# A hybrid decoder layer on eight cores: from the first gate unit on, the low parts of the weight units are made on VectorE instead of GpSimd

## The edit

The units from `ga` 0 on are called late. For a late unit GpSimd does nothing, and VectorE makes the whole `w_lo` in one instruction of 1024 columns, at the place of `split(k)` in its own walk of the list. A second semaphore carries the signal, and TensorE waits on it for late units.

```diff
+def late(k):
+
+    return k >= UNIT["ga", 0]
...
-        w_ready = sig("w_ready", UNITS)
+        w_ready = sig("w_ready", UNITS[:UNIT["ga", 0]])
+        w_ready_late = sig("w_ready_late", UNITS[UNIT["ga", 0]:])
...
                 if kind == "split":
 
                     k, = args
+                    if late(k):
+                        continue
                     s = k % RING
                     pool.wait_ge(w_hi_done.sem, w_hi_done.at(*UNITS[k]))
...
             for stage in SCHEDULE:
                 kind, args = stage[0], stage[1:]
-                if kind == "wdt":
+                if kind == "split":
+
+                    k, = args
+                    if not late(k):
+                        continue
+                    s = k % RING
+                    dve.wait_ge(w_hi_done.sem, w_hi_done.at(*UNITS[k]))
+                    dve.tensor_tensor(w_lo[s][:], w_raw[s][:], w_hi[s][:].bitcast(F32), ALU.subtract)\
+                        .then_inc(w_ready_late.sem, 1)
+                elif kind == "wdt":
...
             def unit(stage, n):
-                pe.wait_ge(w_ready.sem, w_ready.at(*stage))
+                ready = w_ready_late if late(UNIT[stage]) else w_ready
+                pe.wait_ge(ready.sem, ready.at(*stage))
                 return unit_parts(stage, n)
```

## What the kernel has to compute

```python
h = rms_norm(x, norm_g[i])
proj = h @ w_in[i]
z, xbc, dt_raw, u, z_pool, g_a, g_b = jnp.split(proj, split_idx, axis=-1)
...
y_a = ssd_chunked(x_ssm, dt, a_neg, b_ssm, c_ssm)      # chunked scan, then gate by silu(z), group norm
...
y_b = causal_multiscale_pool(u, pool_mix_w[i], pool_mix_b[i], pool_scale[i]) * jax.nn.silu(z_pool)
merged = jax.nn.sigmoid(g_a) * (y_a @ w_branch_a[i]) + jax.nn.sigmoid(g_b) * (y_b @ w_branch_b[i])
x = x + merged @ w_out[i]
gate = jax.nn.sigmoid(rms_norm(x, ple_norm_g[i]) @ w_ple_gate[i])
x = x + gate * (p[i] @ w_ple_up[i])
...
return rms_norm(x, final_g)
```

## Where the time went without the edit

| | |
|---|---|
| median of 3 | 912.39 us (912.23 to 913.96) |
| profiled execution | 912.78 us, span 911.0 us on its slowest core |
| TensorE matmul busy | 863.5 us (95%) |
| VectorE busy | 653.1 us (72%) |
| ScalarE busy | 514.1 us (56%) |
| GpSimd busy | 627.1 us (69%), of it 578.9 us for `w_lo` |
| chain that ended last | PE 81%, DVE 5%, ACT 3%, POOL 3% |

### Its profile

How to read it: one execution, slowest core, us unless ns; L and a number is a source line. 1 busy time by engine, 2 the same in 40 slices (tenths; PEclk the granted TensorE clock), 3 DMA queues, 4 the chain that set the end, 5 groups by cost and what they waited for, 6 DMA issues and landing times.

```text
span 911.0 us, 13226 instructions; the slowest of 8 cores (904.7 to 911.0 us)
## 1 busy us (share of the span) xinstructions
PE 863.5 (95%) x4732; PEld 738.1 (81%) x4732; DVE 653.1 (72%) x1074; ACT 514.1 (56%) x771; POOL 627.1 (69%) x758
## 2 busy tenths in 40 slices
PE   5899999999999999999799799989989998999994
PEld 3678888888888888888688789978888988999883
DVE  4769989879979879979598768668856834422127
ACT  6576656765656765556465464545456445454473
POOL 2547864647854657845457759857876977899994
PEclk9999999999999999999999899999999999999998
DMA  8532325522234622212623253543442344665551
GB/s 262 180 103 70 92 75 157 171 84 72 91 88 143 184 71 88 81 64 70 181 86 116 93 151 116 151 125 116 154 135 85 116 139 139 204 224 172 183 178 47
DMA packets 39377, 115.21 MB, mean 126 GB/s; under 512 B 3568, under 2 KB 12176, under 8 KB 39312
## 3 DMA queue, kind: packets, MB, share of 16 engines
q1 hardware_dynamic: 28640, 102.79, 36.2%
q10 hardware_dynamic: 10672, 11.57, 4.7%
HBM read 113.27 MB, written 1.08 MB: 126 GB/s over the span
## 4 chain that ended last, share of the span: by engine, by line
PE 81%; DVE 5%; ACT 3%; POOL 3%; issue 3%; DMA 2%; ACTq 1%; SPq 0%; DVEq 0%
PE bank L1370 24%; PE bank L1372 23%; PE bank L1371 23%; PE bank L1509 4%; POOL w_lo L690 3%; PE bank L1570 1%; PE bank L1543 1%; DMA xin<-in_x 1%; DVE sg L1343 1%; ACTq L868 1%; DMA xrows<-in_x 1%; PE bank L1463 1%; PE bank L1464 1%; PE bank L1561 1%; ACT w_hi L735 1%
## 5 line engine op out<-in xcount | busy, mean ns | idle before, releaser
L690 POOL TENSOR_TENSOR w_lo<-w_raw,w_hi 128x256 fp32r<-128x256 f32 x696 | 578.9, 865 | 241.4 <-ACT w_hi L735 241.0
L1370 PE MATMUL bank<-h_hi,w_hi 128*128 128x512 f32 (+2 forms) x920 | 337.6, 367 | 2.8 <-ACT ubuf L912 0.8
L1372 PE MATMUL bank<-h_hi,w_lo 128*128 128x512 f32 (+2 forms) x920 | 329.5, 358 | 0.0
L1371 PE MATMUL bank<-h_lo,w_hi 128*128 128x512 f32 (+2 forms) x920 | 329.0, 358 | 0.0
L735 ACT ACTIVATE w_hi<-w_raw 128x1024 fp32r<-128x1024 f32 x174 | 183.1, 1055 | 76.2 <-DMA w_raw<-in_units 61.9
L1370 PEld LDWEIGHTS bank<-h_hi,w_hi 128*128 128x128 f32 x920 | 174.9, 190 | 27.9 <-issue 1.6
L1372 PEld LDWEIGHTS bank<-h_hi,w_lo 128*128 128x128 f32 x920 | 174.4, 190 | 26.0
L1371 PEld LDWEIGHTS bank<-h_lo,w_hi 128*128 128x128 f32 x920 | 174.9, 190 | 22.6
L1130 DVE SCALAR_TENSOR_TENSOR conv_out<-cbuf,par,conv_out 128x512 f32<-128x512 f32 x160 | 140.9, 881 | 38.0 <-ACT conv_out L824 31.8
L830 ACT ACTIVATE conv_out<-conv_out,par 128x512 f32<-128x512 f32 x80 | 57.8, 723 | 108.4 <-DVE conv_out L1134 108.0
L1134 DVE SCALAR_TENSOR_TENSOR conv_out<-cbuf,par,conv_out 128x512 f32<-128x512 f32 x80 | 86.5, 1081 | 0.7
(11 more groups left out here) (234 smaller groups left out, 1234.4 us busy)
## 6 DMA issues: line engine op xcount, KB each, us to landing
w_raw<-in_units SPq DMA_DIRECT2D x174, 512.0 KB, 3.8
xch<-in_x_channels SPq DMA_DIRECT2D x12, 512.0 KB, 8.8
xrows<-in_x ACTq DMA_DIRECT2D x12, 512.0 KB, 5.4
m<-acs_scratch ACTq DMA_DIRECT2D x8, 512.0 KB, 9.3
xin<-in_x SPq DMA_DIRECT2D x4, 512.0 KB, 7.4
mx_raw<-in_w_mix ACTq DMA_DIRECT2D x4, 256.0 KB, 4.0
x<-in_x SPq DMA_DIRECT2D x1, 1024.0 KB, 8.0
out<-y_out SPq DMA_DIRECT2D x2, 512.0 KB, 2.9
```

What stands on the lines that cost most here:

```text
L690: last = pool.tensor_tensor(w_lo[s][:, part], w_raw[s][:, part], w_hi[s][:, part].bitcast(F32), ALU.subtract)
L1370: pe.matmul(dst, lh, rh, start=start, stop=False)
L1371: pe.matmul(dst, lh, rl, start=False, stop=False)
L1372: return pe.matmul(dst, ll, rh, start=False, stop=stop)
```

## Expected

It took GpSimd, making the low parts, as narrowly the limit in the stretch the change touches. Gains of 3.3, 1.2 and 2.4 us sum to 6.9, less 0.5 leaves about 6.4: 906.0 us, range 903.0 to 909.5.

## On the chip

Run time went down by 0.77%.

The changed kernel takes 905.8 us (median of 5, 904.15 to 906.47) against 912.99 us for the kernel before beside it, a ratio of 0.9923 with a 95% interval of 0.9909 to 0.9938: 0.8% faster, about 7 us. The profiled execution spans 904.7 us on its slowest core, against 911.0 us.

What follows compares the result with a forecast made beforehand.

Steps and rivals of the forecast that it cites:

- TensorE is paced by GpSimd between the a units and the wo units: Late stretch: GpSimd's low parts take 2.95 us a unit against TensorE's 2.88; removing this loss gains 3.3 us.
- The wait at the last gate unit: At the end TensorE waits again for a low part from GpSimd; removing the wait gains about 1.2 us.
- VectorE is held while GpSimd works: At the end: a held product makes the last product start 3.3 us after TensorE; unheld about 0.9, gaining 2.4 us.
- VectorE's in-order waits around pooling and mix: Last pooling and mix: splits wait for high parts, low parts perhaps 1 us later, half returned; 0.5 us taken off.

Runs made afterwards that it cites:

- run 13: Not a follow-up run: the verb in "had run 13 to 28 pieces", the length of a GpSimd train at its undisturbed distance of 0.70 us.
- run 15: Not a follow-up run: the verb in "had run 15 such pieces", the length of the GpSimd train that two products met.

## Review

### Why the prediction was right

It gave 906.0 us and 905.8 was measured. Of its four terms two held in size, one was too high on the slowest core only, and one had about the right size for a wrong reason. The gain was 6.4 us by the prediction, 6.3 between the spans of the slowest cores and about 7 by the medians. That the time came out within 0.2 us is luck: single executions of the changed kernel range from 904.15 to 906.47 us, and a gain of 0.64 us that the sum did not have made up for part of what was missed.

The main cause: with GpSimd making the low parts, TensorE starved in the late stretch, and VectorE was shut out behind GpSimd's trains of instructions; with VectorE making them both end. In the traces of the slowest core 3.19 us came from between the second wb unit and the first wo unit (57.91 to 54.72 us), 0.64 from the wo units, 0.75 from the up and gate units, and 2.50 from the end, where the last product starts 0.80 instead of 3.30 us after TensorE. Against it stand 0.79 us lost around the last pooling.

- **TensorE is paced by GpSimd between the a units and the wo units, 3.3 us.** Right, 3.19 us. Three units took 9.01 us and now take 8.64, which is 72 matmuls at 0.12 us. With GpSimd keeping all low parts but those of the eight gate units the stretch stayed at 57.91 us. The prediction took GpSimd's 2.95 us for a unit as its pace; undisturbed its pieces were 0.70 us apart, 2.79 us for a unit, and the rest lay under VectorE instructions with both inputs in SBUF. So by estimate GpSimd would have kept ahead of TensorE's 2.88 us without them, which no run shows by itself. With no low parts made at all this stretch takes the same 54.72 us, so VectorE's 1.23 us for a unit are hidden completely. The wo units gave another 0.64 us that the sum did not have.
- **The wait at the last gate unit, 1.2 us.** Too high for the slowest core: the wait fell from 1.09 to 0.47 us, as VectorE makes that low part behind two products and two sums of its own, and the stage from the first up unit on became 0.75 us shorter. On the seven other cores of the same execution the wait is gone, and that stage is 28.43 to 28.66 us instead of 29.97 to 30.05, so there the term was rather too low.
- **VectorE is held while GpSimd works, 2.4 us at the end.** Right, 2.50 us. The instruction held longest was the first product behind the gate units: 7.38 us before, 0.69 in the changed kernel. With VectorE making only the gate units' low parts it took 0.69 us and the end shrank to 0.76 us; with GpSimd making only those it took 6.53 us again. That GpSimd's train does it, and not the low parts as data, was shown with no low parts at all from the first gate-a unit on: useless GpSimd subtractions between finished tiles, run without a break, held the product for 6.95 us, to 0.55 us after the train's end, and for 5.86 us or more on seven of eight cores (0.89 on the eighth); with a wait of GpSimd for its own fourth piece each time, it took 0.69 to 1.23 us.
- **VectorE's in-order waits around pooling and mix, 0.5 us net.** The size was near, 0.79 us, but the place was not. The prediction put it at the low parts of the last group's activations. The trace shows it earlier: VectorE waits 4.48 us for the high part of the first gate-a unit (its low part starts at 750.09) with the second half of the last y behind it, so that half is ready at 754.1 instead of 749.6. ScalarE's square and next high part follow it, and `ubuf`, the buffer of the last pooling, is filled from 755.70 instead of 754.24, and the next time from 761.76 instead of 760.43. TensorE stands 2.44 instead of 0.83 us for this second filling. With GpSimd left to make the low parts of the seven units from the first gate-a unit to the second a unit, the stage from the last diagonal matmuls to the first a unit is back at 35.42 us from 36.23; with no low parts it is 32.80.

The Trainium skill, page "SBUF — State Buffer", section "SBUF: two separate sides", says that a VectorE instruction with two SBUF inputs and a GpSimd instruction that reads SBUF exclude each other, and that the first to start has the port pair for the whole instruction. If VectorE got its turn after the piece that is running, a hold here would last at most one piece, 0.7 us. The trace agrees for trains that were broken (1.06, 1.19, 1.22 us instead of 0.69) and with VectorE instructions that take an input from PSUM, which kept 0.69 us inside a train; for long unbroken trains it differs, as the measured 5.9 to 7.6 us is seven to ten pieces, and the measurement decides.

The Trainium skill, page "GPSIMD Engine Reference", section "Instruction dispatch", says that each of GpSimd's cores begins the next instruction as soon as it has finished its share of the last. Cores that drift apart would leave no moment in which the port is free, and a wait for completion would bring them together again. No run here shows the cores one by one, and it does not explain the two products that got in after 15 unbroken pieces (0.89 and 0.98 us), so this stays a conjecture.

### What to carry to other kernels

Where VectorE and GpSimd both work from SBUF, look in the timeline for VectorE instructions several times as long as their siblings of the same shape that end with a GpSimd train; what stands behind them is the true price of the GpSimd work, and the waits list will not name it. Moving such work to VectorE pays even if VectorE gets busier, as long as it is hidden behind TensorE; if it has to stay, break the train with a wait on its own completion ahead of the critical VectorE instruction, which took the product from 6.95 to 0.69 us here, though the last product still started 3.2 us after TensorE instead of 4.4. And put work that waits for another engine behind, not ahead of, the chain that TensorE needs next: a low part of 1.2 us put off the work behind it on VectorE by 4.5 us, most of it its wait for ScalarE.

### What was not expected of the hardware

The hold has two sizes. In a train that was broken a few pieces before, VectorE got in after at most about one piece. In long trains it was mostly shut out until the end: in all traces of this case 41 VectorE instructions were held over three or more pieces, and 39 of them met a train that had run 13 to 28 pieces at its undisturbed distance of 0.70 us. The other two had 7 pieces ahead of them, and why those were held is open. Two products met a train that had run 15 such pieces and got in after the next one (0.89 and 0.98 us); why those were not held is open too. Each VectorE instruction that gets in breaks the train, so a VectorE that comes often was not shut out for long, and the one that came after a pause paid. And the reverse: useless GpSimd work at the end of the changed kernel, for which no matmul waits, brought it from 905.8 to about 912 us. Some 4 us of that is GpSimd's own half of the final gain, which came to stand behind the useless work.
